# Mixture-of-experts passes: scatter and selection placed ahead of the gate product on TensorE

### What is the reference?

```python
lg = (t @ rg_w + rg_b)                    # 4 groups, the best one is taken
le = einsum('td,gde->tge', t, re_w) + re_b  # 4 experts a group, the best two are taken
comb = onehot(g_star) * w_e * pg_star     # weight of each of the 16 experts for each token
for g in range(4):
    hid = silu(einsum('td,edf->tef', t, w_gate[g])) * einsum('td,edf->tef', t, w_up[g])
    y = y + einsum('tef,efd->td', hid * comb[:, g, :, None], w_down[g])
x = x + g2 * y
```

### What does the change do?

In each pass the scatter of the preceding pair and the selection now stand ahead of the g product on TensorE. No other engine's stream is changed, and no instruction is added or taken away.

```diff
                         with pe.If(full > 0):
                             dense_pass(l)
-                    up(l, i, "g")
                     if i:
                         scatter(l, i - 1)
                     selection(l, i)
+                    up(l, i, "g")
                     up(l, i, "u")
                     if i < NPAIR - 1:
                         gather_rows(l, i + 1)
```

### What does the profiler show before the change?

The page is one execution under the profiler, slowest core; times in us unless marked ns, Lnnn a source line. Parts: engine busy times, 40 slices in busy tenths (PEclk is TensorE's granted clock), DMA queues, the critical chain, the costliest instruction groups (busy, mean ns, idle before and its releaser), DMA issues.

```text
span 925.8 us, 13833 instructions
## 1 busy us (share of the span) xinstructions
PE 825.3 (89%) x5680; PEld 435.7 (47%) x5680; DVE 391.3 (42%) x1005; ACT 232.7 (25%) x521; POOL 0.5 (0%) x5
## 2 busy tenths in 40 slices
PE   2599999998899999989879999889799999988985
PEld 0278864554433443434337786455344344333422
DVE  0159366735623232322233846673653233232223
ACT  1241066414211110111031117640411111111103
POOL 0000000000000000000000000000000000000000
PEclk8589999999899999999999999989989999999998
DMA  8998549954199999999994755950419999999971
GB/s 333 390 346 299 187 156 384 402 246 181 46 429 428 429 428 425 427 427 427 412 385 158 266 183 188 405 226 1 181 73 428 429 426 426 425 430 428 426 328 69
DMA packets 63102, 293.52 MB, mean 317 GB/s; under 512 B 2485, under 2 KB 12853, under 8 KB 50745
## 3 DMA queue, kind: packets, MB, share of 16 engines
q1 hardware_dynamic: 62880, 292.01, 78.8%
q10 hardware_dynamic: 152, 0.54, 0.2%
HBM read 291.49 MB, written 1.05 MB: 316 GB/s over the span
## 4 chain that ended last, share of the span: by engine, by line
PE 75%; DMA 7%; ACT 7%; DVE 6%; issue 4%; SPq 1%; ACTq 0%; DVEq 0%
PE bank L576 23%; PE bank L375 12%; PE bank L598 11%; PE bank L791 6%; PE bank L535 3%; PE bank L421 3%; PE bank L613 3%; DMA ring<-moe_w_up_in 2%; DMA ring<-ada_w_in 2%; DMA ring<-moe_w_gate_in 2%; PE bank L385 2%; PE bank L546 2%; PE bank L522 2%; PE bank L496 1%; DVE xn L1238 1%
## 5 line engine op out<-in xcount | busy, mean ns | idle before, releaser
L576 PE MATMUL bank<-ring,arena 128*32 128x512 f32 x2048 | 232.9, 608 | 21.0 <-issue 18.0
L576 PEld LDWEIGHTS bank<-ring,arena 128*32 128x32 f32 x2048 | 69.8, 112 | 167.4 <-issue 167.2
L375 PE MATMUL bank<-hT,ring 128*128 128x256 f32 x512 | 114.5, 384 | 2.9 <-ACT hT L927 2.9
L598 PE MATMUL bank<-ring,hidT 128*32 128x512 f32 x1024 | 114.9, 601 | 1.8 <-ACT hidT L962 1.6
L375 PEld LDWEIGHTS bank<-hT,ring 128*128 128x128 f32 x512 | 97.9, 192 | 21.8 <-issue 5.3
L1321 DVE TENSOR_TENSOR x<-bank,x 128x512 f32<-128x512 f32 x64 | 39.7, 683 | 99.6 <-PE bank L613 99.5
L421 PE MATMUL bank<-ring,scz 128*32 128x512 f32 x384 | 55.0, 696 | 22.5 <-DMA ring<-ada_w_in 22.5
L598 PEld LDWEIGHTS bank<-ring,hidT 128*32 128x32 f32 x1024 | 33.3, 111 | 70.9 <-issue 69.4
L1305 DVE SCALAR_TENSOR_TENSOR raw<-bank,wslot,grow 128x512 f32<-128x512 f32 x32 | 24.0, 750 | 93.1 <-PE bank L598 93.1
L791 PE MATMUL bank<-ring,yT 128*128 128x512 f32 x128 | 56.1, 593 | 2.0 <-DVE hT L1201 2.0
L1299 DVE TENSOR_TENSOR arena<-bank,arena 128x512 f32<-128x512 f32 x16 | 11.1, 692 | 94.3 <-issue 59.0
(11 more groups left out here) (247 smaller groups left out, 863.1 us busy)
## 6 DMA issues: line engine op xcount, KB each, us to landing
ring<-moe_w_gate_in SPq DMA_DIRECT2D x32, 2048.0 KB, 17.1
ring<-moe_w_up_in SPq DMA_DIRECT2D x32, 2048.0 KB, 17.2
ring<-moe_w_down_in SPq DMA_DIRECT2D x32, 2048.0 KB, 16.0
ring<-ada_w_in SPq DMA_DIRECT2D x24, 2048.0 KB, 14.7
ring<-w_in_in SPq DMA_DIRECT2D x8, 2048.0 KB, 12.9
ring<-w_out_in SPq DMA_DIRECT2D x4, 2048.0 KB, 19.2
ring<-cmp_k_w_in SPq DMA_DIRECT2D x2, 2048.0 KB, 13.2
ring<-cmp_v_w_in SPq DMA_DIRECT2D x2, 2048.0 KB, 8.4
```

What stands on the lines that cost most here:

```text
L375: last = mm(b[:, at + i * S:at + (i + 1) * S], w[:, k, c0 + i * P:c0 + (i + 1) * P], hT[:, k, :], start=(k == 0), stop=(k == KD - 1))
L576: last = mm(b[o:o + QUAD, :], xg[:, k, o:o + QUAD], w[j][:, k * CH:(k + 1) * CH], start=(k == 0), stop=(k == KD - 1))
L598: last = mm(opsum[h][o:o + QUAD, :], hidT[i % 2][:, j * P + o:j * P + o + QUAD], w[c][:, j * D + h * CH:j * D + (h + 1) * CH], start=(j == ...
```

### How fast was the old version?

| what | value |
|---|---|
| time, median of 3 runs | 928.25 us (926.13 to 932.75) |
| the profiled execution, its own time | 927.58 us |
| its span in the profile | 925.8 us |
| TensorE busy | 825.3 us (89%) |
| VectorE, ScalarE busy | 391.3 us (42%), 232.7 us (25%) |
| mean DMA rate over the span | 317 GB/s |
| DMA rate in the slices of the passes | 412 to 430 GB/s |
| start of g in passes 2 to 7 of layer 0 (chain of waits) | 296.88, 324.60, 352.96, 382.34, 413.26, 447.36 us |
| TensorE's wait ahead of g, passes 4 to 7 of layer 0 | 0.62, 1.45, 2.71, 4.46 us |
| TensorE's granted clock, mean | 0.956 of full speed |

### What did the forecast say?

TensorE bounds the first half of each layer, the weight stream the second; the stream's shift of 6.3 to 8.0 us in layer 0 and 4.7 to 6.4 in layer 1, 12.7 together, gave 941 us, 8 in 10 between 933 and 949.

### Faster or slower?

The edit cost 2.6% of the run time.

| | before | after |
|---|---|---|
| time, median | 927.47 us | 950.28 us (946.82 to 954.04, 4 runs) |
| ratio | 1 | 1.0255, 95% interval 1.0221 to 1.0290 |
| profiled execution, its own time | 927.58 us | 947.45 us |
| its span | 925.8 us | 945.7 us |
| TensorE busy | 825.3 us (89%) | 825.1 us (87%) |

The account below looks back on a forecast made before the run.

Parts of the forecast that it names:

- The first pass starts g about 6.3 us later: Pass 0 of each layer: the selection waits for the routing weights, so g starts about 6.3 us later.
- half clock costs 1.7 us more in layer 0: Pass 0, layer 0: after idling g takes 8.71 us, not 7.07, so its end moves by 8.0 us.
- Each later pass waits 1.5 us: Later passes: the scatter waits 1.5 us for the down product's low parts; the pass grows from 27.7 to 29.2 us.
- This second cost: The scatter's waits in later passes, seven times 1.5 us, 10.5 us a layer, claimed to be mostly hidden.
- the old waits of 9.2 us in layer 0: TensorE's waits ahead of g from pass 4 on, up to 4.46 us, claimed to be swallowed by g's later start.
- g of the last pass may run at full clock: Pass 7: g may run at full clock, 1.7 us less than before.
- The weight stream, shifted by its late start: Weight loads start later because g of pass 0 frees the first two ring buffers later; shift 11.0 to 14.4 us together.
- The other side: The stream catches up its late start and ended waits pay the rest, time near 929 us; within 1%: 0.22.

### Why was the prediction right in direction and too low?

The forecast was 941 us, with a range up to 949; the kernel took 950.28 us, 2.55% more than before.

The main cause of the loss is the first pass of each layer. The selection there multiplies by the routing weights, which VectorE finishes some 6 us after the g product could start. With the g product behind the selection TensorE stood idle for 6.8 us in each layer. The first pass grew by 7.55 us in layer 0 (28.12 to 35.67) and by 6.31 us in layer 1 (29.68 to 35.99), 13.9 of the 21.5 us that the passes lost. With the new order in the first pass alone the passes lost 15.8 us, with it in all others alone 6.1 us.

1. *The first pass starts g about 6.3 us later, and half clock costs 1.7 us more in layer 0.* Right. The g product of layer 0 started at 250.01 us in place of 243.35, 6.7 us later. The end of g was put at 8.0 and 6.4 us later; less the 0.7 us of selection that no longer follow it, the first pass should grow by 7.3 and 5.7 us, 13.0 in sum, and 13.9 was measured.

2. *Each later pass waits 1.5 us for the chain behind the down product, and lasts 29.2 us in place of 27.7.* Right in size: 1.47 us, and passes of 29.27 us.

3. *This second cost is mostly hidden, since it swallows the old waits of 9.2 us in layer 0.* This is the step that failed: the sum put what is left of the second cost at nothing, and 7.6 us were left. Of the 9.2 us only the 4.8 of passes 4 to 6 were swallowed. The 4.46 us of the last pass stood behind a branch: TensorE reads a flag there that says whether an expert has too many tokens, and branches past a dense pass that is not run on these inputs. Without the flag and the branch the kernel before took 916.95 us in place of 926.12, and g of the last pass waited 1.63 us in layer 0 and nothing in layer 1, with all the data still loaded. In the changed kernel this wait stands ahead of the scatter, 4.5 us long, so nothing of it was won. Six waits of 1.47 us are 8.8 us a layer. Set against them were 5.0 us of old waits ahead of the products with the weights and 1.7 us of half clock in layer 0 (2.1 us left, 1.85 measured in passes 1 to 6), and 5.05 us of waits in layer 1 (3.8 us left, 3.57 measured).

4. *g of the last pass may run at full clock, 1.7 us less.* It does in layer 0 and nearly so in layer 1, but that won nothing. The idle stretch of 4.5 us ahead of it is still there, and now the scatter and the selection run at half clock behind it (scatter 3.75 us in place of 2.25), and in layer 0 down as well (8.77 us in place of 7.08). The last pass became longer by 1.86 and 0.36 us.

5. *The weight stream, shifted by its late start, sets the end.* Wrong. In the changed kernel the g and u products have 0.0 us of idle time ahead of them. With only half of each expert matrix loaded in layer 1 passes 1 to 6 took 175.60 us against 175.61. With the new order kept out of the first pass, so that the loads start early again, they took 175.59 and 175.61. TensorE's chain of down, result, scatter, selection, g and u sets the pace. By the stream's shift the passes should have lost 12.7 us; they lost 21.5. Of the difference 5.4 us lie in passes 1 to 6 and 2.2 in the last (steps 3 and 4), where the sum had nothing left for them, and 1.2 in the first pass. That the 12.7 us come near the 13.9 of the first pass does not speak for the stream: both follow from the late start of g, and TensorE's own path gives it without the stream. The two are close, though. An estimate: the six loads of 2048 KB that a pass needs are 12.6 MB, 29.5 us at the 427 GB/s of the page's slices, against passes of 27.7 us of TensorE before, whose waits therefore grew from pass 4 on, and of 29.27 us after.

6. *The other side: the stream catches up, and the time stays near 929 us.* It did catch up, as step 5 shows, but TensorE's own chain had become the longer one.

What the wait in the last pass consists of is shown in part. The flag is read and tested while the down product still runs (by 440.9 us; down ends at 442.89), so the reading itself isn't the wait. From that test to the next matmul it takes 6.2 to 6.8 us with full loads, before and after the change, and 3.8 us with half the loads. Without the branch there is no such wait. In every kernel with the branch one packet of the instruction queue falls in this time: 3.5 to 3.9 us after the test with full loads, 1.0 us after it with half loads, and the first matmul follows 2.6 to 2.9 us later each time. So the part that depends on the DMA is the time until this packet; the rest was the same even with the DMA engines otherwise idle. Without the branch none falls in the 1.63 us that are left in layer 0, and the kernel moves 45 such packets in place of 49. That fits a fetch of instructions that shares the DMA engines with the weights. The Trainium skill, "Runtime: NRT & Kernel Launch", section "Instruction fetch mechanics", says that a taken branch to a target outside the instruction window makes the engine fetch that page by DMA before it can go on. The runs agree in that the wait goes with the branch, holds such a packet and shrinks with less DMA traffic. What the packet carries isn't named in the profile, and no run moved the target nearer, so that it is the code behind the branch is argued and not shown.

Also open: by the timed runs the new order in the first pass alone cost 20.8 us and in all others alone 7.4 us, 28.2 together, where the whole change cost 22.8. The passes in the profiled executions (15.8, 6.1 and 21.5 us) do add up. The 95% intervals of the two runs reach from 19.3 to 24.2 us and from 4.3 to 9.8 us, and the parts outside the passes vary by 4 to 5 us between executions of all these kernels, so the difference may be noise; no run settles it.

### What carries over to other kernels?

An operation that looks small (0.7 us of selection) pins what stands behind it to its latest input: before moving it forward in an in-order stream, look up when each of its inputs is ready in the first pass as well as in the middle ones. A long product between a result and its use is what hides the result's chain on the other engines; taking it out costs that chain in every pass (1.47 us here), less what was idle there. Idle time that the profile puts down to "issue" has to be attributed before it is counted as slack: here half of the 18.0 us of it ahead of the weights' products stood behind a branch, and a branch's wait moves along to whatever comes next.

### What did the runs show of the hardware?

- A branch past a large block that isn't run cost TensorE 6.5 us from the flag's test to the next matmul while the DMA ran at 419 to 421 GB/s, and 3.8 us with half the loads. Down hid the first 2 us; the rest was idle. A packet of the instruction queue came 3.5 to 3.9 us after the test, 1.0 us after it where the DMA engines were otherwise idle; the first matmul started 2.6 to 2.9 us behind it in all eight places (both layers of the kernels before and after, with full loads and with half loads in layer 1).
- The clock after an idle stretch didn't go by the length of the stretch alone. Behind 2.71 us of idle time g took 8.77 us in the kernel before (mean granted clock 0.80), behind 2.70 us at the same place it took 7.07 us in that kernel without the branch (1.00), and behind 2.48 us it took 8.63 us in the latter's layer 1 (0.81).
